# One attention stage of a transformer step: the order of sixteen heads, the scores against cached keys, and the values of the sample rows

## The edit

The heads run as eight stick-breaking heads and then eight forgetting heads. High and low part of q lie side by side in one tile. For t = 8 the past scores of each sequence are one product with the cached keys as the stationary operand and the sequence's 16 high and 16 low queries as the moving one; VectorE adds the two halves into `zt` and TensorE transposes the sum back. The transposed weights of t = 8 go to a tile `W2` for two heads, and their values are multiplied once for each pair of heads, after the odd head. In each step TensorE makes the transposes ahead of the scores, ScalarE copies transposes ahead of the other functions, and y is taken out of PSUM one step later. The row of forgetting sums has two buffers. The masks are made in another order, and the two padded query tiles are gone.

```diff
-                qhi, qlo, ks = [[first_q[i], sb(name, [P, T], F32R)] for i, name in enumerate(("qhi1", "qlo1", "ks1"))]
+                qs = [first_q[0], sb("q1", [P, 2, T], F32R)]
+                ks = [first_q[1], sb("ks1", [P, T], F32R)]
-                fb = sb("fb", [P, SEQ + 2 * P])
-                qmhi = sb("qmhi", [P, NB * (P + NQ)], F32R)
-                qmlo = sb("qmlo", [P, NB * (P + NQ)], F32R)
+                fb = [sb(f"fb{j}", [P, SEQ + 2 * P]) for j in both]
+                zt = sb("zt", [P, P])
+                W2 = [sb(f"W2{f}", [P, 2, 2, P]) for f in both]
...
-                heads = [(k % 2, k // 2) for k in range(2 * H)]
+                heads = [(k // H, k % H) for k in range(2 * H)]
+                pair_of = lambda f, h: (f * H + h) // 2
...
+                late = lambda n: items[n][2] == TT - 1
+                paired = lambda n: late(n) and items[n][1] % 2 == 1
+                has_pv = lambda n: paired(n) or not late(n)
+                n_pv = [sum(1 for i in range(n) if has_pv(i)) for n in range(NI + 1)]
+                y_base = [sum(3 if h % 2 else 2 for _, h in heads[:k]) for k in range(2 * H)]
+                y_use = lambda n: y_base[n // TT] + items[n][2] // 4
+                y_last = lambda n: items[n][2] in (3, TT - 2) or paired(n)
+                y_parts = [2 if paired(n) else 1 for n in range(NI) if y_last(n)]
+                y_done = [sum(y_parts[:y]) for y in range(len(y_parts) + 1)]
-                FIRST_MASK, MASKS = 5, 1 + 2 * 2 + 4 + 2 * 4
+                DIAGONAL, FIRST_MASK, MASKS = 2, 5, 1 + 2 * 2 + 2 + 2 * 4
...
-                    step.inc(pool.memset(zer[:], 0.0))
-                    step.inc(pool.memset(blank[:], 0.0))
-                    step.inc(pool.memset(SC[:, SEQ:SEQ + 1], 1.0))
                     step.then_wait(pool, pool.memset(mdiag[0][:], 0.0))
                     past_only(mdiag[0], 0)
+                    step.inc(pool.memset(zer[:], 0.0))
+                    step.inc(pool.memset(SC[:, SEQ:SEQ + 1], 1.0))
+                    step.inc(pool.memset(blank[:], 0.0))
                     step.inc(pool.memset(mdiag[1][:], 0.0))
-                    for f in both:
-                        step.inc(pool.memset(mnew[f][:], 0.0))
-                    step.inc(pool.memset(qmhi[:].bitcast(F32), 0.0))
-                    step.then_wait(pool, pool.memset(qmlo[:].bitcast(F32), 0.0))
+                    step.inc(pool.memset(mnew[0][:], 0.0))
+                    step.then_wait(pool, pool.memset(mnew[1][:], 0.0))
...
+                            if h >= 2:
+                                sp.wait_ge(min_ready, TT * (h - 1))
+                            load_f(h)
+                        if k % 2 == 0 and k:
+                            if k >= 4:
+                                sp.wait_ge(pv_done, n_pv[TT * (k - 2)])
+                            load_v(k // 2)
...
-                            pe.wait_ge(qm_hi, n // TT + 1)
-                            pe.wait_ge(qm_lo, n // TT + 1)
-                            pe.wait_ge(kc_in[f], KC_DMAS * (h + 1))
+                            pe.wait_ge(kc_in[side], KC_DMAS * (n // TT // 2 + 1))
                             for b in range(NB):
-                                for j, qm in enumerate((qmhi, qmlo)):
-                                    pe.matmul(G[:, g, 0:P], qm[:, b * P:(b + 1) * P], kc[f][:, b * PAST:(b + 1) * PAST],
-                                              start=b == 0 and j == 0, stop=b == NB - 1 and j == 1)
-                            m = part(G[:, g, P:2 * P], ks[f][:, SEQ:T], mnew[f])
-                        m.then_inc(z_ready, 1)
+                                new = slice(SEQ + b * NQ, SEQ + (b + 1) * NQ)
+                                m = pe.matmul(G[:, g + 1, b * 2 * NQ:(b + 1) * 2 * NQ], kc[side][:, b * PAST:(b + 1) * PAST], qs[side][:, :, new],
+                                              start=True, stop=True)
+                            m.then_inc(z_past, 1)
+                            part(G[:, g, P:2 * P], ks[side][:, SEQ:T], mnew[f])
+
+                    def turn_past(n):
+                        pe.wait_ge(z_summed, n // TT + 1)
+                        pe.transpose(G[:, slot(n), 0:P], zt[:], ident[:]).then_inc(z_ready, 1)
...
+                        if not late(n):
+                            out, w = G[:, 4 + y % 2, (t % 4) * P:(t % 4 + 1) * P], WT[n % 2]
                             for b in range(nblocks(n)):
-                                m = pe.matmul(out, vt[f][:, b, :], w[:, b, :], start=b == 0, stop=b == nblocks(n) - 1)
+                                m = pe.matmul(out, vt[v][:, b, :], w[:, b, :], start=b == 0, stop=b == nblocks(n) - 1)
                         else:
-                            pe.matmul(out, vt[f][:, TT - 1, :], w[:, 1, :], start=True, stop=False)
+                            out = G[:, 4 + y % 2, 0:2 * P]
+                            pe.matmul(out, vt[v][:, TT - 1, :], W2[v][:, 1].rearrange("p e n -> p (e n)"), start=True, stop=False)
+                            pair = out.rearrange("p (e n) -> p e n", e=2)
                             for b in range(NB):
-                                m = pe.matmul(out[:, b * NQ:(b + 1) * NQ], vc[f][:, b, :], w[:, 0, b * NQ:(b + 1) * NQ],
-                                              start=False, stop=b == NB - 1)
+                                new = slice(b * NQ, (b + 1) * NQ)
+                                m = pe.matmul(pair[:, :, new], vc[v][:, b, :], W2[v][:, 0, :, new], start=False, stop=b == NB - 1)
                         m.then_inc(pv_done, 1)
 
-                    pe.wait_ge(masks, FIRST_MASK)
+                    pe.wait_ge(masks, DIAGONAL)
                     for i in range(-AHEAD, NI + 1):
+                        if 0 <= i < NI:
+                            turn(i)
                         if 0 <= i + AHEAD < NI:
                             scores(i + AHEAD)
-                        if 0 <= i < NI:
-                            turn(i)
-                        if 0 <= i - 1 < NI:
+                        if 0 <= i - 1 < NI and has_pv(i - 1):
                             values(i - 1)
+                        if 0 <= i + AHEAD < NI and late(i + AHEAD):
+                            turn_past(i + AHEAD)
...
+                            if late(n):
+                                act.activation(W2[pair_of(*items[n][0:2]) % 2][:, :, items[n][1] % 2, :], TB[:, x % 2, 0:nb * P].rearrange("p (b n) -> p b n", n=P),
+                                               ACT.Copy).then_inc(t_taken, 1)
...
-                        dve.tensor_copy(qmlo[:].rearrange("p (b x) -> p b x", x=P + NQ)[:, :, 0:NQ],
-                                        qlo[f][:, SEQ:T].rearrange("p (b i) -> p b i", i=NQ).bitcast(F32)).then_inc(qm_lo, 1)
+                    def add_past(n):
+                        parts = G[:, slot(n) + 1, 0:2 * P].rearrange("p (b j i) -> p b j i", j=2, i=NQ)
+                        if n >= TT:
+                            dve.wait_ge(z_ready, n - TT + 1)
+                        dve.wait_ge(z_past, n // TT + 1)
+                        dve.tensor_copy(zt[:].rearrange("p (b i) -> p b i", i=NQ), parts[:, :, 0, :]).then_inc(z_first, 1)
+                        dve.wait_ge(z_first, n // TT + 1)
+                        dve.tensor_tensor(zt[:].rearrange("p (b i) -> p b i", i=NQ), parts[:, :, 1, :], zt[:].rearrange("p (b i) -> p b i", i=NQ),
+                                          ALU.add).then_inc(z_summed, 1)
...
-                    for i in range(-AHEAD, NI + 1):
+                    for i in range(-AHEAD, NI + 2):
+                        if 0 <= i + 3 < NI and late(i + 3):
+                            add_past(i + 3)
                         if 0 <= i + 2 < NI and items[i + 2][0] == 0:
                             stick(i + 2)
-                        if 0 <= i + 3 < NI and items[i + 3][0] == 1:
+                        if 0 <= i + 3 < NI and items[i + 3][0] == 1 and not late(i + 3):
                             least(i + 3)
                         if 0 <= i + 2 < NI and items[i + 2][0] == 1:
                             invert(i + 2)
-                        if 0 <= i < NI and i % TT == 2:
-                            widen(i // TT)
-                        if 0 <= i - 1 < NI and y_last(i - 1):
-                            low_y(i - 1)
+                        if 0 <= i + 3 < NI and items[i + 3][0] == 1 and late(i + 3):
+                            least(i + 3)
+                        if 0 <= i - 2 < NI and y_last(i - 2):
+                            low_y(i - 2)
```

More of the change, by code:

```diff
@@ L592, in load_first @@
                             sp.wait_ge(o_out[j], 16 * 2 * 8)
-                        for dst, src, row in zip(first_q, (qkhi_d, qklo_d), (0, 0)):
+                        for j, src in enumerate((qkhi_d, qklo_d)):
                             for half in range(2):
-                                sp.dma_start(dst[half * HD:(half + 1) * HD, :].bitcast(F32), src[row, 0:HD, :]).then_inc(first_in, 16)
```

(59 more changed lines are left out.)

69 lines of the change are left out of this document (20 added, 49 removed).

## The computation

```python
def sb_attend(q_pos, q, k, v, k_pos):                      # 8 stick-breaking heads of 64
    z = einsum('bhqd,bhkd->bhqk', q, k) * HEAD_DIM ** -0.5
    mask = k_pos[None, :] < q_pos[:, None]
    log_skip = where(mask, log_sigmoid(-z), 0.0)
    later = lax.cumsum(log_skip, axis=3, reverse=True) - log_skip
    w = where(mask, exp(log_sigmoid(z) + later), 0.0)
    return einsum('bhqk,bhkd->bhqd', w, v)

def fox_attend(q_pos, q, fq, k, v, k_pos, fk):              # 8 forgetting heads of 64
    z = einsum('bhqd,bhkd->bhqk', q, k) * HEAD_DIM ** -0.5
    z = z + fq[..., :, None] - fk[..., None, :]             # running sums of log forget values
    z = where(k_pos[None, :] <= q_pos[:, None], z, -inf)
    return einsum('bhqk,bhkd->bhqd', softmax(z, axis=-1), v)

# around it: h = modulated rmsnorm(x); q, k, v of both mixers = h @ w_in;
# merge by gates and w_out; mixture of 16 experts (top 2); final rmsnorm
```

## Where the time went without the edit

| | before |
|---|---|
| time, median of 3 runs | 1678.64 us (1678.54 to 1680.18) |
| the profiled execution: time, span | 1679.18 us, 1677.2 us |
| busy share of the span: PE, DVE, ACT, POOL | 90%, 56%, 46%, 11% |
| attention stage, first and last score of t = 8 | 635.8 us, 971.3 us |
| stretch 700 to 750 us: busy PE, DVE, ACT | 48.94, 36.92, 37.10 us of 50 |
| granted TensorE clock in that stretch | 1.00 |

### Profiler output for the unedited kernel

One profiled execution on the slowest core, in us unless ns is written; L12 is line 12 of the kernel. 1 busy time (PEld: TensorE's weight loads), 2 busy tenths in 40 slices (PEclk: granted clock), 3 DMA queues, 4 the chain that ended last, 5 costly groups with the idle time before them and its releaser, 6 DMA issues. The chain is left out here.

```text
span 1677.2 us, 23870 instructions
## 1 busy us (share of the span) xinstructions
PE 1505.5 (90%) x8837; PEld 1339.7 (80%) x8837; DVE 932.4 (56%) x1173; ACT 778.5 (46%) x1109; POOL 181.5 (11%) x131
## 2 busy tenths in 40 slices
PE   5999999999999979999999989969955998999950
PEld 3689899999999969988889979958854876788840
DVE  7622012223333237777777735442246997999948
ACT  8622011223333327777777732121113876787833
POOL 0000000000000010000000002111103333334320
PEclk9999999999999989999999989989976999999985
DMA  8355444457566669775566233444316899999538
GB/s 295 91 155 179 130 132 148 140 175 222 184 208 206 201 181 231 184 189 137 139 153 153 72 101 123 154 145 159 113 50 208 260 337 287 274 278 285 104 52 324
DMA packets 233077, 300.14 MB, mean 179 GB/s; under 512 B 86441, under 2 KB 171537, under 8 KB 232954
## 3 DMA queue, kind: packets, MB, share of 16 engines
q1 hardware_dynamic: 223458, 264.01, 51.6%
q0 software_dynamic: 9504, 34.61, 8.6%
HBM read 264.23 MB, written 87.81 MB: 210 GB/s over the span
## 5 line engine op out<-in xcount | busy, mean ns | idle before, releaser
L745 PE MATMUL G<-hhi,proj_whi 128*128 128x384 f32 x768 | 178.6, 341 | 0.0
L745 PE MATMUL G<-hhi,proj_wlo 128*128 128x384 f32 x768 | 176.2, 337 | 0.0
L745 PE MATMUL G<-hlo,proj_whi 128*128 128x384 f32 x768 | 176.1, 337 | 0.0
L1977 DVE TENSOR_TENSOR experts_ulo<-plain,experts_uhi 128x2048 fp32r<-128x2048 f32 x66 | 150.8, 2286 | 18.1 <-ACT experts_uhi L1921 12.4
L1081 PE MATMUL G<-items_WT,items_vt 128*128 128x128 f32 x1152 | 150.4, 276 | 0.5 <-ACT items_WT L1134 0.2
L1921 ACT ACTIVATE experts_uhi<-plain 128x2048 fp32r x66 | 126.7, 1921 | 34.2 <-PEq L80 23.4
L1081 PEld LDWEIGHTS G<-items_WT,items_vt 128*128 128x128 f32 x1152 | 139.1, 192 | 2.4 <-ACT items_WT L1134 1.9
L745 PEld LDWEIGHTS G<-hhi,proj_whi 128*128 128x128 f32 x768 | 136.0, 188 | 2.7 <-DVE proj_wlo L825 2.3
L745 PEld LDWEIGHTS G<-hhi,proj_wlo 128*128 128x128 f32 x768 | 137.8, 188 | 0.0
L745 PEld LDWEIGHTS G<-hlo,proj_whi 128*128 128x128 f32 x768 | 137.7, 188 | 0.0
L1878 PE MATMUL G<-experts_uhi,experts_ghi 128*128 128x512 f32 x264 | 108.6, 411 | 9.1 <-DVE experts_glo L1981 8.7
(11 more groups left out here) (314 smaller groups left out, 3141.3 us busy)
## 6 DMA issues: line engine op xcount, KB each, us to landing
plain<-in_w_dram SPq DMA_DIRECT2D x132, 512.0 KB
plain<-in_w_dram SPq DMA_DIRECT2D x33, 1024.0 KB
proj_wraw<-in_w_ada_dram SPq DMA_DIRECT2D x32, 512.0 KB
proj_wraw<-in_w_in_dram SPq DMA_DIRECT2D x20, 512.0 KB
qkhi_d<-proj_ohi SPq DMA_DIRECT2D x16, 576.0 KB, 2.8
qklo_d<-proj_olo SPq DMA_DIRECT2D x16, 576.0 KB, 3.0
gate_d<-proj_full SPq DMA_DIRECT2D x16, 576.0 KB, 3.6
merge_sg<-gate_d SPq DMA_DIRECT2D x16, 576.0 KB, 6.6
```

Of the source, the lines that this page charges most:

```text
L745: m = pe.matmul(G[:, g + c, 0:CH], w[r][:, k, :], a[:, k, c * CH:(c + 1) * CH], start=k == 0 and q == 0, stop=k == KD - 1 and q == 2)
L1977: dve.tensor_tensor(half(ulo[j], c), raw_up(side[n], c), half(uhi[j], c).bitcast(F32), ALU.subtract).then_inc(u_lo, 1)
```

## On the chip

The kernel needs nearly the same time, 0.42% less.

| | before | after |
|---|---|---|
| time, median of 5 runs | 1678.64 us (1677.65 to 1680.89) | 1672.28 us (1668.62 to 1672.88) |
| ratio to before, 95% interval | | 0.9958 (0.9946 to 0.9970) |
| the profiled execution: time, span | 1679.18, 1677.2 us | 1671.85, 1670.1 us |

The change made the kernel 0.42% faster, 6.4 us by the medians. The forecast was 1664 us, 14.6 us less.

The account below looks back on a forecast made before the run. TensorE was taken to bound attention, with VectorE limiting the stick-breaking half after the change. Gains of 14.7 + 8 x 0.1 + 1, less about 2 for new waits, gave 14.5 us, so 1664 us, between 1652 and 1675.

Parts of the forecast that it names:

- Forgetting half: Eight forgetting heads of the attention stage: TensorE stays the bound, 1.84 us less a head, 14.7 us gained.
- Stick-breaking half: Eight stick-breaking heads: VectorE's work adds to 21.9 us, about 22.3 us a head expected, 0.1 us gained each.
- about 2 us for new waits: Deduction from the summed gains of the whole change, for waits it newly causes: about 2 us.
- The order of heads: Attention stage: alternating light forgetting heads hid VectorE's load; eight stick-breaking heads in a row can't, so hardly a gain there.
- TensorE as the pace of the kernel before: Attention stage before the change: TensorE sets the pace, busy 48.9 us of 50, at 22.4 us a head.
- First mask: Start of the attention heads: the first mask comes earlier and returns 1 us.
- the way to the other side: Stick-breaking heads: TensorE's new transposition and VectorE wait for each other, 24.9 us a head, 1683 us; chance of slower 0.08.

## Looking back

### Why the prediction was right in its direction and wrong in its size

The forecast was 1664 us, 14.6 us faster; the kernel went from 1678.64 to 1672.28 us, 6.4 us faster, inside the stated range of 1652 to 1675 us near its slow end.

**The main cause.** The removed TensorE work is worth its time where TensorE is busy throughout, in the eight forgetting heads: 22.0 to 20.25 us a head. In the eight stick-breaking heads TensorE and VectorE wait for each other, and there the change made a head 1.0 us longer, 22.7 to 23.7 us. 8 x 1.75 - 8 x 1.0 = 6 us. With as many TensorE instructions as before, but all else of the change, the kernel took 1695.92 us. So the removal is worth 23.6 us, and the other parts of the change cost 17 us, all of it in the stick-breaking heads (25.0 us there, against 22.7 us before; 22.1 us in the forgetting ones, against 22.0 us). The 22.7 and 22.0 us are cut where the last weights of a head are copied; the mean of both, 22.35 us, doesn't hang on the cut. In the stick-breaking heads the forecast had 0.8 us of gain and, in the whole kernel, 2 us of cost; the runs show 8 x 2.3 us lost there (22.7 to 25.0 us) and 8 x 1.3 us gained by the removal (25.0 to 23.7 us). That the direction still came out right is in part luck.

**Forgetting half: right.** It was to gain 1.84 us a head from counting recorded instructions at 114 and 116 ns each; it gained 1.8 us (2.1 us against the mean of both kinds before). Seven past products put back into such a head (products of queries with cached keys) cost 0.7 us. That the count and not the shape has to be priced is what the rows show (a 16-column product at 116 ns, a 32-column one at 112 ns).
**Stick-breaking half: the step that failed.** It was said to be paced by the sum of VectorE's work, estimated at 21.9 us with 1.3 us for gaps, so that a head would take 22.3 us and keep a gain of 0.1 us. The work was sized well: VectorE was busy 127.7 us of 150 there, 20.2 us of a head of 23.7 us. The gaps were not: they are 3.5 us. A head has a stretch where VectorE's long tiles set the pace (the scans and products of 640 to 1,024 keys, 723.2 to 735.8 us: VectorE busy 12.15 us of 12.56, while TensorE waits 2.4 us) and a stretch of 10.5 to 11.6 us ahead of it, in which VectorE has short tiles and stands, 2.15 us of it ahead of the low part of y, the attention's output. In every second head, where the values of a pair of heads are multiplied, TensorE is busy for all of this stretch (11.64 us of 11.64); in the others neither engine is full (9.04 and 7.48 us of 10.53). A head lasts as long as the two stretches one after the other, not as long as the busiest engine's work. That the scores run only three items ahead, so that neither engine can use its idle time of one stretch in the other, is the likely reason; no run changed that depth. The term "about 2 us for new waits" of the whole sum should have been 8 x 1.1 us, the forecast gain of 0.1 us and the measured loss of 1.0 us, for the stick-breaking heads alone.

Three runs show that this loop sets the pace. With half of VectorE's product left out (2.5 us a head) the stick-breaking head fell by 1.9 us, and the stretch of long tiles from 12.5 to 10.8 us. With the low part of y taken one step later it fell by 1.1 us, to 22.55 us, though no work was removed. And seven past products put back, 0.8 us of TensorE in the midst of VectorE's stretch, made a stick-breaking head no longer at all: 23.1 us with and without them. The Trainium skill, page "TensorE: Matmul & The Clock Gate", section "Architectural detail: the array is 16× 32×32, not 1× 128×128", says that VectorE and ScalarE work their queues off strictly in order. The run with the later y agrees: the scan that stood behind y had its input 1.9 us before it started, and 1.1 us came back.

The later low part of y was no gain for the whole kernel (1678.29 us), since the forgetting heads then lost 1.9 us each in the mean. Once in two heads TensorE stood 2.3 us for a bank of PSUM that came free too late; then the granted clock fell to 0.50 (1.2 GHz) for a while, and the head's same products kept TensorE busy 1.8 us longer, 22.8 us against 21.0 us.

**The order of heads: wrong.** The forecast said that light forgetting heads in between had hidden VectorE's load, and that eight heavy heads in a row could not. With the heads alternating again and all else of the change, the time was 1672.74 us, and a head took 22.0 us in the mean of both kinds, as with the kinds apart. The order of heads costs and brings nothing.

**TensorE as the pace of the kernel before: misread.** It was busy 48.9 us of 50, but part of that, the sixteen past products, lay in VectorE's long stretch. That stretch took 12.63 us with them and takes 12.56 us with eight: taking them away turned them into waiting, 1.0 us per stick-breaking head before, 2.7 us after.

**First mask: small, and mostly lost again.** About 1 us was forecast; the first copy of transposed weights ends 1.8 us earlier (625.0 against 626.8 us), but the first head's mask for the sample rows comes only 0.4 us earlier (635.4 against 635.8 us).

**What lengthened the stick-breaking heads is settled in part.** The parts of the change other than the removal cost 2.3 us in such a head. VectorE's sum of the past scores, with the transposition behind it, accounts for 0.4 us: without it the head took 23.3 us. The forecast had named this loop as the way to the other side, at 24.9 us a head; it is there, but it is small. The later y is no cost but a gain; back at its old place it made the kernel 7 us slower. Undoing TensorE's order in a step, alone (1669.45 us) or with ScalarE's (1671.48 us), left the heads at 23.9 and 24.05 us and only moved the wait, from VectorE's products to the sum or to ScalarE's copies. Each part was undone alone or in pairs; which of them together would give back the rest was not found, and values for each head singly instead of for pairs were not tried apart from their count. The stretch of long tiles is in sum as long as before the change, so what was lost lies ahead of it.

### What to carry to other kernels

Where two engines hand items to each other a few items ahead, add up the stretches of a period by the engine that is limiting in each, not the engines' totals; an engine that is busy 98% of the time (146.8 us of 150 before the change) may still have work that only fills a wait. Removed work counts only in the stretch where its engine is the one waited for, and it is priced best by issuing what is left of it twice in the changed kernel and reading the period kind by kind. In a queue that is worked off in order, an instruction that waits for the other engine belongs behind the ones that could run already, as long as the buffer it frees isn't wanted sooner. And where an edit makes TensorE stand longer, read the granted clock behind the wait before pricing it: here a wait of 2.3 us went with a head that was 4.1 us longer.
